# Squares summed over feature halves: one product of ones per head in the first three quads of the HGRN2 layer

**Profiler page.** The page is one execution under the profiler, slowest core; times in us unless marked ns, Lnnn a source line. Parts: engine busy times, 40 slices in busy tenths (PEclk is TensorE's granted clock), DMA queues, the critical chain, the costliest instruction groups (busy, mean ns, idle before and its releaser), DMA issues.

```text
span 1577.0 us, 24101 instructions
## 1 busy us (share of the span) xinstructions
PE 1569.5 (100%) x8707; PEld 1305.2 (83%) x8707; DVE 813.1 (52%) x1439; ACT 639.5 (41%) x1114; POOL 399.6 (25%) x766
## 2 busy tenths in 40 slices
PE   9999999999999999999999999999999999999998
PEld 8888888888887888888888888888888888888887
DVE  7874685586577733544333454433245541434445
ACT  6563563464354543333232433332343342243333
POOL 5211011013300082222273211248022225502210
PEclk9999999999999999999999999999999999999999
DMA  6434223223621453444344444436344434534422
GB/s 190 114 88 121 83 87 110 84 87 110 187 80 43 123 148 94 118 106 90 114 136 119 113 100 97 105 94 164 85 117 117 110 74 132 143 91 112 107 77 67
DMA packets 278534, 171.04 MB, mean 108 GB/s; under 512 B 69248, under 2 KB 251216, under 8 KB 278448
## 3 DMA queue, kind: packets, MB, share of 16 engines
q1 hardware_dynamic: 212512, 139.64, 32.3%
q0 software_dynamic: 23792, 29.13, 6.0%
q10 hardware_dynamic: 42144, 1.05, 1.5%
HBM read 144.37 MB, written 5.71 MB: 95 GB/s over the span
## 4 chain that ended last, share of the span: by engine, by line
PE 95%; POOL 3%; DVE 1%; issue 0%; ACT 0%; DMA 0%; POOLq 0%; ACTq 0%
PE proj L571 82%; PE inner L571 3%; POOL v L525 2%; PE inner L953 2%; PE inner L948 2%; PE inner L884 1%; PE inner L820 1%; PE inner L906 1%; PE inner L823 1%; PE inner L784 1%; PE inner L809 1%; POOL v L534 0%; PE proj L717 0%; PE inner L898 0%; PE inner L830 0%
## 5 line engine op out<-in xcount | busy, mean ns | idle before, releaser
L1407 DVE TENSOR_TENSOR w_lo<-raw,w_hi 128x1024 fp32r<-128x1024 f32 x252 | 307.4, 1221 | 458.7 <-ACT w_hi L1001 455.6
L571 PE MATMUL proj<-u_hi,w_hi 128*128 128x512 f32 x1280 | 505.4, 395 | 0.0
L571 PE MATMUL proj<-u_hi,w_lo 128*128 128x512 f32 x1280 | 498.8, 390 | 0.0
L571 PE MATMUL proj<-u_lo,w_hi 128*128 128x512 f32 x1280 | 498.6, 390 | 0.0
L1001 ACT ACTIVATE w_hi<-raw 128x1024 fp32r<-128x1024 f32 x252 | 265.4, 1054 | 177.3 <-PE proj L571 116.4
L571 PEld LDWEIGHTS proj<-u_hi,w_lo 128*128 128x128 f32 x1280 | 240.3, 188 | 51.1
L571 PEld LDWEIGHTS proj<-u_hi,w_hi 128*128 128x128 f32 x1280 | 240.4, 188 | 49.7 <-ACT qk L1017 0.4
L571 PEld LDWEIGHTS proj<-u_lo,w_hi 128*128 128x128 f32 x1280 | 240.5, 188 | 48.1
L545 POOL DMA_DIRECT2D rows<-qx x240 | 118.0, 500 | 260.3 <-DVE qx L1835 258.5
L571 PE MATMUL proj<-w_hi,u_hi 128*128 128x512 f32 x440 | 173.7, 395 | 0.0
L571 PE MATMUL proj<-w_lo,u_hi 128*128 128x512 f32 x440 | 171.5, 390 | 0.0
(11 more groups left out here) (219 smaller groups left out, 1662.1 us busy)
## 6 DMA issues: line engine op xcount, KB each, us to landing
raw<-at_w_in SPq DMA_DIRECT2D x160, 512.0 KB, 4.3
raw<-hg_w_in SPq DMA_DIRECT2D x63, 512.0 KB, 4.0
rows<-qx POOLq DMA_DIRECT2D x240, 44.0 KB, 2.7
raw<-hg_w_out SPq DMA_DIRECT2D x16, 512.0 KB, 3.5
raw<-at_w_out SPq DMA_DIRECT2D x16, 512.0 KB, 4.7
v<-rows POOLq DMA_DIRECT2D x64, 64.0 KB, 2.0
v<-qk POOLq DMA_DIRECT2D x192, 16.0 KB, 3.3
v<-x SPq DMA_DIRECT2D x4, 512.0 KB, 6.4
```

Source lines behind the costliest of these rows:

```text
L571: ins = nc.tensor.matmul(bank[:, :], stationary(a), moving(b), start=(first and n == 0), stop=(last and n == 2))
L1407: nc.vector.tensor_tensor(w["lo"][:, slot, :], raw[:, slot, :], w["hi"][:, slot, :].bitcast(F32), ALU.subtract).then_inc(w_ready, 1)
```

**Timings so far.**

| | before |
|---|---|
| time, median of 3 runs (lowest, highest) | 1579.25 us (1578.45, 1579.79) |
| profiled execution: time, span | 1578.75 us, 1577.0 us |
| granted TensorE clock, mean | 1.0 |
| TensorE products (PE), busy | 1569.5 us, 100% |
| TensorE weight loads (PEld) | 1305.2 us, 83% |
| VectorE (DVE), ScalarE (ACT), GpSimd (POOL) | 813.1 us 52%, 639.5 us 41%, 399.6 us 25% |
| chain that ended last, by engine | PE 95%, POOL 3%, DVE 1% |
| low part of a weight tile (VectorE, 252 times) | mean 1,221 ns |
| high part of a weight tile (ScalarE, 252 times) | mean 1,054 ns |
| products of ones by `osq_hi` and by `osq_lo` | 16 each, from 68.6 to 497.7 us |
| idle time of PE between 40 and 520 us that the waits show | 0.7 us in two waits |

**Computes.**

```python
def hgrn2_mixer(u, w_in, lb, norm_g, w_out):
    q, f_pre, i_in, gate = ...                 # u @ w_in, 2048 columns each
    ...
    _, o = lax.scan(step, s0, (chunks(q), chunks(k), chunks(log_f), chunks(i_in)))
    o = o.transpose(1, 0, 3, 2, 4).reshape(B, S, HG_HEADS, HG_DV)
    o = o * lax.rsqrt(jnp.mean(o * o, axis=-1, keepdims=True) + EPS)
    o = o.reshape(B, S, D_INNER) * norm_g.astype(jnp.float32)
    y = o * jax.nn.silu(gate.astype(jnp.float32))
    return y.astype(u.dtype) @ w_out
```

**Patch.** In the first three quads a head's squares are written in two halves of the features, both to the lower 64 partitions; VectorE adds them; the high part of the sum goes to the lower 64 partitions of `osq_hi` and the low part to its upper 64, and one product of ones by `osq_hi` replaces the two. `norm_sum` of heads 0 to 2 of a quad moves from behind half 4 of the next head to behind the scores in half 0 of the head after it; that of head 3 moves from behind half 4 to behind half 5 of the value products. ScalarE's and VectorE's programs are put in another order to follow.

```diff
-            def norm_sum(g):
+            def norm_sum(g, transfer):
                 pe.wait_ge(osq_ready, g + 1)
+                if transfer:
+                    nc.tensor.matmul(p_ss[:, :], ones_r[:, :], osq["hi"], start=True, stop=True).then_inc(osum_done, 1)
+                    return
                 nc.tensor.matmul(p_ss[:, :], ones_r[:, :], osq["hi"], start=True, stop=False)
                 nc.tensor.matmul(p_ss[:, :], ones_r[:, :], osq["lo"], start=False, stop=True).then_inc(osum_done, 1)
...
-                elif half == 3 + late:
-                    norm_sum(g)
+                elif half == 3 and not transfer:
+                    norm_sum(g, transfer)
+                elif half == 5 and transfer and h == HQ - 1:
+                    norm_sum(g, transfer)
+                if half == 0 and h and by_transfer(last, h - 1):
+                    norm_sum(g - 1, True)
...
             def square(g, transfer):
                 act.wait_ge(O_done, g + 1)
-                nc.scalar.activation(square_of(transfer), p_O[:, :], ACT.Square).then_inc(squared, 1)
+                if transfer:
+                    nc.scalar.activation(tmp[low_half, 0, :], p_O[low_half, :], ACT.Square)
+                    nc.scalar.activation(tmp[low_half, 1, :], p_O[high_half, :], ACT.Square).then_inc(squared, 1)
+                    act.wait_ge(halves_added, g + 1)
+                    nc.scalar.activation(osq_hi[low_half, :], tmp[low_half, 0, :], ACT.Copy).then_inc(osq_hi_ready, 1)
+                    return
...
             def hg_body(q, last):                     # ScalarE, for each head h
...
                     nc.scalar.activation(ef[:, :], proj[bank][:, :], ACT.Exp, scale=-1.0).then_inc(bank_free[bank], 1)
+                    if h > 1 and by_transfer(last, h - 2):
+                        y_high(head(q, h - 2), h - 2)
...
                     split_hi(HG, q, 3 * h + Q_, last)
-                    if late:
-                        out_rstd(before)
...
-                    if late and h < HQ - 1:
-                        y_high(before, h - 1)
...
+                    if late:
+                        out_rstd(before)
                     sigmoid(g)
-                    if late and h == HQ - 1:
-                        y_high(before, h - 1)
                 g = head(q, HQ - 1)
-                square(g, by_transfer(last))
+                if by_transfer(last, HQ - 2):
+                    y_high(g - 1, HQ - 2)
+                square(g, by_transfer(last, HQ - 1))
...
+            def add_halves(g):                        # VectorE
+                dve.wait_ge(squared, g + 1)
+                nc.vector.tensor_tensor(tmp[low_half, 0, :], tmp[low_half, 0, :], tmp[low_half, 1, :], ALU.add)\
+                    .then_inc(halves_added, 1)
...
             def osq_low(g, transfer):
                 dve.wait_ge(osq_hi_ready, g + 1)
+                if transfer:
+                    nc.vector.tensor_tensor(osq_hi[high_half, :], tmp[low_half, 0, :], osq_hi[low_half, :].bitcast(F32),
+                                            ALU.subtract).then_inc(osq_ready, 1)
+                    return
...
             def hg_body(q, last):                     # VectorE, for each head h
...
                     if h:
+                        mask_scores(before)
+                        if h > 1 and by_transfer(last, h - 2):
+                            dve.wait_ge(y_made, head(q, h - 2) + 1)
                         gate(HG, q, h - 1, before, 3 * (h - 1) + G_)
-                        mask_scores(before)
...
                     bound(ef, sigf_bounded)
+                    if h > 1 and by_transfer(last, h - 2):
+                        y_low(head(q, h - 2), h - 2)
...
-                    if h:
-                        osq_low(before, late)
+                    if late:
+                        add_halves(before)
...
-                    decays(link, q, h, g, soon and h == HQ - 1, by_transfer(last))
+                    decays(link, q, h, g, soon and h == HQ - 1, by_transfer(last, h))
+                    if late:
+                        osq_low(before, True)
                     split_lo(HG, q, 3 * h + Q_, last)
-                    if late and h < HQ - 1:
-                        hg_output(link, before)
...
                     split_lo(HG, q, 3 * h + G_, last)
-                    if late and h == HQ - 1:
+                    if late:
                         hg_output(link, before)
-                    if late:
-                        y_low(before, h - 1)
                 g = head(q, HQ - 1)
+                if by_transfer(last, HQ - 2):
+                    mask_scores(g)
+                    dve.wait_ge(y_made, g)
                 gate(HG, q, HQ - 1, g, 3 * (HQ - 1) + G_)
...
+                if by_transfer(last, HQ - 2):
+                    y_low(g - 1, HQ - 2)
                 states(link, g)
...
+                if by_transfer(last, HQ - 1):
+                    add_halves(g)
+                osq_low(g, by_transfer(last, HQ - 1))
                 hg_output(link, g)
                 y_low(g, HQ - 1)
```

More of the change, by code:

```diff
@@ L173, in program @@
         osq = {"hi": osq_hi[:, :], "lo": osq_lo[:, :]}
+        low_half, high_half = slice(0, P // 2), slice(P // 2, P)
         rstd = sb("rstd", [P, S])
@@ L273, in program @@
         kT_done, kT_ready, U_done, state_ready = sems("kT_done kT_ready U_done state_ready")
-        squared, osq_hi_ready, osq_ready = sems("squared osq_hi_ready osq_ready")
+        squared, halves_added, osq_hi_ready, osq_ready = sems("squared halves_added osq_hi_ready osq_ready")
         osum_done, orstd_step, orstd_ready = sems("osum_done orstd_step orstd_ready")
@@ L296, in head, with by_transfer @@
             return q * HQ + h
-        def by_transfer(last):
+        def by_transfer(last, h):
             return not last
-        def square_of(transfer):
-            return tmp[:, 0, :] if transfer else enb[:, :]
         STRIPS = [(c, i) for c in range(NC) for i in range(NC) if c != i]
@@ L432, in body @@
                         h = (n - SLOTS) // HG.per_head
-                        if layer is HG and n - SLOTS == h * HG.per_head and 0 <= h < HQ and by_transfer(last):
+                        if layer is HG and n - SLOTS == h * HG.per_head and 0 <= h < HQ and by_transfer(last, h):
                             wait_turn(sp, sp_met, keys_turned, head(q, h) + 1)
@@ L490, in hg_body @@
                 for h in range(HQ):
-                    if by_transfer(last):
+                    if by_transfer(last, h):
                         move_keys(q, h)
@@ L825, in outputs, with recurrence @@
                 ins.then_inc(O_done, 1)
-            def norm_sum(g):
+            def norm_sum(g, transfer):
                 pe.wait_ge(osq_ready, g + 1)
+                if transfer:
+                    nc.tensor.matmul(p_ss[:, :], ones_r[:, :], osq["hi"], start=True, stop=True).then_inc(osum_done, 1)
+                    return
                 nc.tensor.matmul(p_ss[:, :], ones_r[:, :], osq["hi"], start=True, stop=False)
                 nc.tensor.matmul(p_ss[:, :], ones_r[:, :], osq["lo"], start=False, stop=True).then_inc(osum_done, 1)
-            def recurrence(g, h, half, transfer):
+            def recurrence(g, h, half, last):
+                transfer = by_transfer(last, h)
                 late = 1 if transfer else 0
@@ L849, in hg_body @@
                         if h:
-                            recurrence(head(q, h - 1), h - 1, half, by_transfer(last))
+                            recurrence(head(q, h - 1), h - 1, half, last)
                 for half in range(KT):
@@ L855, in hg_body @@
                         values(HG, q, 0, half // 2, half % 2)
-                    recurrence(head(q, HQ - 1), HQ - 1, half, by_transfer(last))
+                    recurrence(head(q, HQ - 1), HQ - 1, half, last)
                 out_projection(HG, q, last)
@@ L1168, in square @@
                 act.wait_ge(O_done, g + 1)
-                nc.scalar.activation(square_of(transfer), p_O[:, :], ACT.Square).then_inc(squared, 1)
+                if transfer:
[4 more added lines that the diff above has]
+                    return
+                nc.scalar.activation(enb[:, :], p_O[:, :], ACT.Square).then_inc(squared, 1)
                 act.wait_ge(squared, g + 1)
-                nc.scalar.activation(osq["hi"], square_of(transfer), ACT.Copy).then_inc(osq_hi_ready, 1)
+                nc.scalar.activation(osq["hi"], enb[:, :], ACT.Copy).then_inc(osq_hi_ready, 1)
             def out_rstd(g):
@@ L1192, in hg_body @@
                     g, before = head(q, h), head(q, h - 1) if h else None
-                    late, soon = h and by_transfer(last), h and not by_transfer(last)
+                    late, soon = h and by_transfer(last, h - 1), h and not by_transfer(last, h - 1)
                     number, bank, _ = HG.event(q, 3 * h + F_)
@@ L1224, in hg_body @@
                     split_hi(HG, q, 3 * h + G_, last)
-                    if by_transfer(last):
```

(43 more changed lines are left out.)

**Predicted.** The prediction took TensorE to bound the stage: 1579.25 us, minus 2.7 for twelve products, plus 3.6 for waits at three out projections, gives 1580.1, rounded to 1580.0 us; range 1576.2 to 1582.4.

**Outcome.** The kernel needs nearly the same time, 0.21% more.

The changed kernel takes 1582.07 us (median of 19 runs, 1581.04 to 1582.75), the kernel before, run beside it, 1578.87 us (median of 19 runs, 18 of them 1578.21 to 1579.79 and a single one 5193.0): ratio 1.0021, 95% interval 1.0014 to 1.0027. It is slower by 3.2 us. A rise of 0.2% lies on the line between the two outcomes "within 0.2%" and "slower" of the prediction, and the interval reaches to both sides of it.

A forecast was written before the change was run, and what follows sets the result against it.

The forecast's parts named there:

- within 0.2%: Whole kernel: outcome that the time stays within 0.2% of the kernel before; chance 0.77.
- slower: Whole kernel: outcome that the time is slower, beyond the 0.2% band; chance 0.14.
- TensorE bounds the stage, and a product is worth 0.227 us: Changed stage: PE busy 100% of the span; dropping one ones product from each of twelve heads gains 2.7 us.
- The fourth head's sum at half 5 makes the out projection wait, 1.2 us a quad: Before the first out column: TensorE waits about 1.2 us for the weight's w_lo, in three quads 3.6 us.
- The extra VectorE work "just fits" within the quad: Behind the scores: one more 0.7 us subtraction ends about 0.5 us before the sum, running beside TensorE.
- predicted rise of 0.8 us (1579.25 to 1580.0): Whole kernel: 2.7 us of products gained, 3.6 us of out-projection waits lost; called practically no change.
- The strongest way to a slower end, a VectorE chain 1 us longer that makes the sums behind the scores wait (1584.5 us): Behind the scores: the 0.5 us slack is missing, costing nine heads about 0.5 us each; time 1584.5 us.

**Why the prediction was right about the out projection and too low by one wait.**

**Main cause.** The kernel became slower by 3.2 us (1578.87 to 1582.07 us) because the change took 2.7 us of products off TensorE and put two waits on it, 1.9 us in each of three quads. Both are waits for the low part of a weight, which comes late because of what stands ahead of it in the programs of ScalarE and VectorE: at the out projection the fourth head's norm, whose sum (the product of ones) now comes one half later, and at the value weights the third head's added subtraction. With the out weight taken ahead of the fourth head's y, the changed kernel took 1578.0 us; with the third head's subtraction cut to 8 columns, 1580.1 us; with both, 1576.4 us, which is 2.6 us under the kernel before as it ran beside that one (1579.0). So the gain is there, and these two waits are what ate it.

**TensorE bounds the stage, and a product is worth 0.227 us: right.** The forecast took 12 x 0.227 = 2.7 us from the distance between starts, not from the 0.39 us that a product is shown to last. With both waits removed 2.6 us were measured.

**The fourth head's sum at half 5 makes the out projection wait, 1.2 us a quad: right, slightly small.** The trace after shows 1.16 us of later start, and the first products after the wait follow each other more slowly (0.34 us in place of 0.23 for the first), 0.14 us over the whole out projection: 1.3 us, 3.9 us in three quads, and 4.1 us measured when the order of the out weight was turned. The reasoning was a comparison of two times from the same sum: 6.8 us until the weight is ready, 5.7 us until TensorE wants it (1.1 us between these two as they stand; the forecast said about 1.2).

**The extra VectorE work "just fits" within the quad: the step that failed.** The forecast had one more subtraction, between VectorE's last query step and TensorE's scores, end about 0.5 us before the sum behind the scores, and so put its cost at nothing. At the sums it was right: the subtraction ended at 239.58 and the sum began at 240.13 us, and no wait for it appears in the three quads. (Its own times from the kernel before, 217.5 for the end of the query step and 218.5 for the scores, which last 0.7 us, leave 1.0 us. It is about 0.5 because TensorE, with two products of ones gone ahead of the scores, comes 0.45 us sooner, which the forecast does not say.) But the subtraction of 0.69 us was only followed to its own reader. It stands ahead of two weight subtractions in VectorE's program, and behind the fourth head's scores these serve the first value tile, which uses up each weight tile in six products, 1.5 us there (239.26 to 240.77 before), where a head's tile lasts 24 products. There the kernel before had 0.52 us of slack (low part done at 238.74, first product at 239.26), and the low part came 0.78 us later. TensorE itself was ready 0.1 us sooner, since two products of ones ahead of it were gone and only one came in (14.34 us after the third head's state updates with both waits removed, 14.45 before). So the first product started 0.4 us late, and the other 0.2 us went into a slower start behind the wait and a shorter wait for the fourth value weight. The wait is 0.6 us a quad, 1.8 us in all. It is most of the difference between the predicted rise of 0.8 us (1579.25 to 1580.0) and the measured 3.2; the rest is the 0.1 us a quad by which the other wait was larger, and a few tenths that no run separates from noise. That the time still fell inside the range is luck: no term of the sum stood for this wait.

**The strongest way to a slower end, a VectorE chain 1 us longer that makes the sums behind the scores wait (1584.5 us): it did not happen.** The time rose by the same kind of thing one instruction further on.

**At either place of the fourth head's sum TensorE waits.** With that sum put back behind half 4 of the value products the kernel took 1580.8 us, 1.3 us less than the change but still 1.8 us more than the kernel before: the chain of two squares, addition, copy and subtraction ends about 0.8 us too late there, so TensorE waits at the sum in place of the out projection.

**What to carry to other kernels.**

When work is added to an engine that seems half idle, look behind it in that engine's program and not only at who reads its result: every later instruction, up to the next time that engine idles, is delayed by it, and the first reader of those with little slack pays. Compare, for each of them, when it was done before and when its reader began; a stretch in which the bound engine uses up its tiles several times faster than elsewhere is where the slack is least. And when a step moves later, what stands behind it in the same queue may often go ahead of it: putting one weight's copy and subtraction ahead of the end of a norm gave 4.1 us back.

**What the runs showed of the hardware.**

Halving the partitions saved no time: the square of 64 x 512 took 0.57 to 0.60 us on ScalarE where that of 128 x 512 took 0.58 to 0.60, and VectorE's subtraction of 64 x 512 took 0.69 us, as that of 128 x 512 did; with 8 columns it took 0.16 us. So two half-squares and an addition are nearly two squares and a whole addition. The Trainium skill's page "VectorE: DVE Perf Modes" (section "Why `tensor_reduce` can't reduce along partition axis") describes each partition as a lane of its own that streams along the free dimension; the trace agrees, with 0.69 us at 64 and at 128 partitions.

After a wait TensorE did not start at its rate: the first two products after the wait at the out projection were 0.34 us apart, against 0.227 us in the stream, at a granted clock of 1.0 (2.4 GHz). The same 0.34 us stand without any wait behind the scores of the kernel before, from 239.26 to 239.60 us, where TensorE comes from 32 small products; with the out weight made earlier, so that there was no wait, the first two out products were 0.23 us apart.
